# Encoder layer on eight cores: the norm step of the Hyena filters moved behind the second imaginary transform of its unit

## What was changed

In every unit the task `norms` stands behind the task `imag, 2u+1` instead of in front of the unit's `w3`. For TensorE, the three small matmuls of the norm come behind the 8 matmuls of the second imaginary transform. VectorE has no part in the imaginary transforms, ScalarE and GpSimd have none in `norms`; for VectorE the order differs in the last unit alone, where `("split", 1)` now stands ahead of `("norms", 7)`. Nothing else is changed.

```diff
--- before.py
+++ after.py
@@ -268,12 +268,12 @@
             tasks.append(("combine", 2 * u - 1))
         if u == UNITS - 1:
             tasks.append(("split", 0))
-        tasks += [("imag", 2 * u)] + turn[0] + taps[1] + [("norms", u)]
+        tasks += [("imag", 2 * u)] + turn[0] + taps[1]
         if u + 2 < UNITS:
             tasks.append(("w3", u + 2))
         if u == UNITS - 1:
             tasks.append(("split", 1))
-        tasks += [("imag", 2 * u + 1)] + turn[1] + taps[2] + taps[3]
+        tasks += [("imag", 2 * u + 1), ("norms", u)] + turn[1] + taps[2] + taps[3]
         if u + 1 < UNITS:
             tasks.append(("abs", 2 * u + 2))
         tasks += [("real", 2 * u), ("combine", 2 * u)]
```

## The computation

```python
def implicit_filters_fft(L, w1, b1, fr1, w2, b2, fr2, w3):
    ...
    hid = jnp.sin(fr2 * (hid @ w2 + b2))
    h = (hid @ w3).reshape(L, HY_ORDER, 2, HY_WIDTH)
    ...
    h = h * decay[:, None, None, :]
    h = h / (jnp.sum(jnp.abs(h), axis=(0, 2), keepdims=True) + 1e-6)
    hf, hb = h[:, :, 0], h[:, :, 1]
    kfull = jnp.concatenate([hf, jnp.zeros((1, HY_ORDER, HY_WIDTH)), hb[1:][::-1]], axis=0)
    return jnp.fft.rfft(kfull, axis=0)
```

## Baseline

| | |
|---|---|
| time, median of 3 runs | 1035.32 us (1035.0 to 1036.27) |
| profiled execution, its own time | 1037.66 us |
| its span, slowest core | 1035.4 us (cores: 1024.1 to 1035.4) |
| busy in the whole span | PE 603.3 us (58%), DVE 706.1 (68%), ACT 249.0 (24%), POOL 536.4 (52%) |
| 76 to 90 us (a middle unit of the opening), busy of 14.00 us | PE 12.63, DVE 12.00, ACT 10.21, POOL 9.53 |
| 119 to 132 us, busy of 13.00 us | PE 10.44, DVE 10.55, ACT 8.83, POOL 4.71 |
| 132 to 148 us (end of the opening), busy of 16.00 us | PE 12.01, DVE 7.19, ACT 1.70, POOL 9.55 |
| 200 to 500 us, busy of 300.00 us | PE 292.27, DVE 177.89 |
| low half of a piece on DVE (line 146) | 1.906 us mean of 44; 1.19 to 1.23 us around 130 to 137 us |
| VectorE's wait for the last unit's norm sums (line 613) | 0.98 us |

### Its profile

One profiled execution on the slowest core, in us unless ns is written; L12 is line 12 of the kernel. 1 busy time (PEld: TensorE's weight loads), 2 busy tenths in 40 slices (PEclk: granted clock), 3 DMA queues, 4 the chain that ended last, 5 costly groups with the idle time before them and its releaser, 6 DMA issues.

```text
span 1035.4 us, 9113 instructions; the slowest of 8 cores (1024.1 to 1035.4 us)
## 1 busy us (share of the span) xinstructions
PE 603.3 (58%) x2566; PEld 440.0 (42%) x2566; DVE 706.1 (68%) x902; ACT 249.0 (24%) x395; POOL 536.4 (52%) x288
## 2 busy tenths in 40 slices
PE   2999978999999999899988789100000000000004
PEld 0576677888777777688753543000000000000002
DVE  4788744455554467478774755979888787777776
ACT  1577623533434344410012310210101010000000
POOL 2356454433333334256542408585848668769770
PEclk9999988999999999999998899655555555555557
DMA  8546355654444434586439749999999999999995
GB/s 212 129 143 185 134 162 166 203 161 143 144 139 146 162 102 165 183 272 217 159 99 330 270 164 323 320 348 337 336 345 338 326 339 349 330 332 350 334 335 209
DMA packets 50421, 244.27 MB, mean 236 GB/s; under 512 B 6521, under 2 KB 11961, under 8 KB 29700
## 3 DMA queue, kind: packets, MB, share of 16 engines
q0 software_dynamic: 18608, 134.23, 38.0%
q1 hardware_dynamic: 31764, 109.47, 33.3%
HBM read 233.19 MB, written 10.49 MB: 235 GB/s over the span
## 4 chain that ended last, share of the span: by engine, by line
DMA 18%; DVE 10%; issue 10%; POOL 9%; PE 9%; ACT 0%; DVEq 0%; ACTq 0%; POOLq 0%
DMA expert_rows_idft<-peer_v,picks 5%; POOL expert_rows_w_out L1807 3%; DMA expert_rows_x<-peer_u,picks 2%; DMA expert_rows_w_out<-peer_v,picks 2%; PE mixing_acc L1241 2%; DMA expert_rows_idft<-peer_u,picks 2%; DMA expert_rows_x<-peer_v,picks 2%; DMA norm_gain<-peer_u,picks 2%; PE mixing_acc L1252 2%; DMA expert_rows_w_out<-peer_u,picks 2%; POOL expert_rows_x L1807 2%; PE mixing_acc L1345 1%; POOL norm_gain L1807 1%; POOL norm_bias L1807 1%; PE mixing_acc L1405 1%
## 5 line engine op out<-in xcount | busy, mean ns | idle before, releaser
L244 PE MATMUL mixing_acc<-ones_sb 128*128 128x128 f32 x48 | 8.1, 336 | 357.6 <-DVE expert_sums L1864 357.6
L146 POOL TENSOR_TENSOR in_w_split<-raw_weights,in_w_split 128x1024 fp32r<-128x1024 f32 x44 | 112.2, 2551 | 173.3 <-ACT in_w_split L140 173.3
L244 PEld LDWEIGHTS mixing_acc<-ones_sb 128*128 128x128 f32 x48 | 7.5, 243 | 358.6 <-issue 358.4
L892 PE MATMUL in_acc<-h0T_split,in_w_split 128*128 128x512 f32 (+1 forms) x320 | 120.9, 378 | 6.4 <-PEq L295 3.3
L893 PE MATMUL in_acc<-h0T_split,in_w_split 128*128 128x512 f32 (+1 forms) x320 | 120.6, 377 | 0.0
L894 PE MATMUL in_acc<-h0T_split,in_w_split 128*128 128x512 f32 (+1 forms) x320 | 120.6, 377 | 0.0
L146 DVE TENSOR_TENSOR in_w_split<-raw_weights,in_w_split 128x1024 fp32r<-128x1024 f32 x44 | 83.7, 1906 | 49.0 <-ACT in_w_split L140 48.9
L140 ACT ACTIVATE in_w_split<-raw_weights 128x1024 fp32r<-128x1024 f32 x88 | 89.3, 1053 | 26.1 <-DMA raw_weights<-w_in 23.8
L892 PEld LDWEIGHTS in_acc<-h0T_split,in_w_split 128*128 128x128 f32 x320 | 61.1, 191 | 18.5 <-issue 8.0
L525 PE MATMUL filter_spectrum_acc<-taps_sum_difference,filter_dft 128*128 128x256 f32 x256 | 64.8, 403 | 2.5 <-DVE spectrum_piece L625 2.5
L893 PEld LDWEIGHTS in_acc<-h0T_split,in_w_split 128*128 128x128 f32 x320 | 61.1, 191 | 10.2
(11 more groups left out here) (324 smaller groups left out, 1488.6 us busy)
## 6 DMA issues: line engine op xcount, KB each, us to landing
raw_weights<-w_in SPq DMA_DIRECT2D x88, 512.0 KB, 5.4
spectra<-spectrum_piece SPq DMA_DIRECT2D x16, 512.0 KB, 3.4
filter_spectrum<-spectra SPq DMA_DIRECT2D x16, 512.0 KB, 4.9
h<-x SPq DMA_DIRECT2D x4, 1024.0 KB, 13.2
w_out_rows<-w_out SPq DMA_DIRECT2D x4, 1024.0 KB, 7.7
wq_in_Y<-peer_wq SPq DMA_DIRECT2D x4, 1024.0 KB, 15.0
wq_in_w_out<-peer_wq SPq DMA_DIRECT2D x4, 1024.0 KB, 9.2
w_pairs<-f_w SPq DMA_DIRECT2D x8, 256.0 KB, 8.0
```

The costliest lines, as they stand in the source:

```text
L146: engine.tensor_tensor(self.part(i, 1), self.raw[:, i % RAW, :], self.part(i, 0).bitcast(F32), ALU.subtract).then_inc(self.lo_ready[i % 2], 1)
L244: pe.matmul(bank[:, 0:P], ones[:, :], ones[:, :], start=True, stop=True)
L892: pe.matmul(out, hi, xs[:, 0, k, 0:cols], start=k == 0, stop=False)
```

## Measured

New time over old: 1.0086, so slower.

The time went up. The median of 26 runs after the change is 1050.68 us, that of 26 runs of the kernel before 1036.05 us; the ratio of the two is 1.0086 (95% interval 1.0055 to 1.0118). Measured once more beside the kernel before, on one chip and in the same hours, the change gave 1044.08 us against 1037.51 us, ratio 1.0063 (1.0035 to 1.0092). The medians, and in part the ratios too, hold executions in which pairs of neighbouring cores ran for long at a lowered clock, which comes with every kernel here (68 of 224 core spans in the first measurement of the change, 10 of 96 at its repetition, and 18 of 232 of the kernel before beside these), so the 14.6 us between the first two medians are not the change's alone.

A forecast was written before the change was run, and what follows sets the result against it. The prediction took TensorE and VectorE together to bound the opening to about 144 us, each waiting for the other by turns. It summed -1.8 + 0.8 = -1.0 us to 1034.3 us, within 1031.6 to 1037.6.

The forecast's parts named there:

- the charge of 0.8 us: Last unit, VectorE: low half of piece 3, about 1.2 to 1.9 us, ahead of the correction, partly in a 0.98 us wait.
- the strongest other side: Last unit: two small VectorE steps each wait for a GpSimd subtraction, correction 3 to 4 us later, 1037.5 us; slower: chance 0.18.
- widens the hole: Last unit, TensorE: real transforms wait for VectorE's correction until 136.51 us, so moving the transform forward only enlarges the hole behind it.
- TensorE's wait for GpSimd's sum can be saved: Opening, TensorE: 5.6 us in six waits for GpSimd's last addition can be saved, 2.5 us of it in the last unit.
- The gain of 1.8 us in the sum: Units before the last: taps come earlier, 0.3 to 0.6 us in each of five units, 1.5 to 3 us, likeliest 1.8.
- nothing is saved in the last unit by moving the transform: Last unit, TensorE: the moved transform saves 0 us, as the real transforms wait for VectorE's correction.

## Review

### Why the prediction was wrong

**The main cause.** The change is slower because in the last unit of the opening VectorE does the low half of weight piece 3 ahead of the norm. That alone, with every other engine in its old order, made undisturbed cores (those without a long stretch of lowered clock) 4.8 us longer (3.9 to 5.6), of the 6.2 us (5.3 to 7.1) of the whole change. With the whole change on TensorE and VectorE's old order kept they were 2.6 us longer (1.2 to 4.0).

**The step that failed there is the charge of 0.8 us; its mechanism was named, but only as a rival.** The prediction charged 0.8 us for the piece in front of the correction, and put the strongest other side at 1037.5 us: two small VectorE steps that each wait for one of GpSimd's long subtractions, the correction 3 to 4 us later. It came 139.97 - 136.51 = 3.46 us later in the trace. The step that forms the lag-0 row (L607) took 2.55 us beside GpSimd's subtractions, where it had taken 0.94 us ahead of them; the correction itself (L616) took 1.97 us, and 2.14 us before. Before, one of the two small steps fell into GpSimd's 6 us, after the change both do. That is 2.55 - 0.94 = 1.6 us of the delay. The rest, about 2 us, is the piece itself: VectorE waited 0.66 us for ScalarE to make its high half, and its low half took 2.24 us beside GpSimd, where it had taken 1.19 us. The two small steps each read two operands from on-chip memory. The Trainium skill, "SBUF — State Buffer", section "Who interferes with whom", says that such a VectorE instruction and a GpSimd instruction that reads on-chip memory exclude each other, and the later one waits for the earlier to finish; the trace agrees, with the correction, 0.41 us long in the middle unit, at about 2 us each time it falls behind the start of a subtraction. No run took GpSimd's subtractions away, so that it is they that hold VectorE is read from the rows. The term of 0.8 us was mis-sized: with the change in the last unit alone, undisturbed cores were 5.2 us longer (3.9 to 6.3).

**What the rival lacked was the clock.** The rival stopped at 3 to 4 us; the opening ended 6.2 us later. With the transform moved in front of the norm, nothing was left for TensorE to do while VectorE was at it: it sat idle for 6.25 us, the granted clock went from 1.00 to 0.50 (1.2 GHz) near 136 us, and the 16 real matmuls took 6.74 us. With 54 matmuls of constants in that wait they took 3.69 us, and the opening ended 3.0 us sooner, counted from the norm matmuls. The prediction saw that the moved transform "widens the hole" and gave the hole no price. It had also read the 7.11 us of the 24 matmuls before, over three times 1.97, as such a hole. On the core that it read it was mostly the clock, 0.70 as the mean of 132 to 136 us and 0.50 from 134 to 136, behind the wait of 2.52 us for GpSimd. On cores 1 and 5 of the same execution the clock stayed full, and there the hole was, 1.15 us, with the matmuls at 1.97 + 3.69 us. So the transform that was moved away had, on six of eight cores, met the low clock and filled the wait itself.

**"TensorE's wait for GpSimd's sum can be saved" failed.** The prediction started the second imaginary transform at 77.39 us, the moment TensorE is free. It never could start there: the same transform waits for VectorE to have combined the bank's last spectrum, and that ended at 78.81 us. After the change it started at 78.93 us, before it 78.95. The norm step had been standing in a wait that was there anyway; moved, it left the wait (TensorE's waits for the combine rose from 2.5 to 7.1 us) and came 2.7 us later itself, so that VectorE, which was to take the sums up at 80.52 us, stood 1.20 us for them, and the next taps came 0.7 us later, not 0.6 us earlier. The row that shows the transform's start does not show this wait, as the norm step covered it; the wait on `combined` in the code and the end of L625 do. The gain of 1.8 us in the sum was 2.7 us of loss (1.5 to 3.9) when the order was changed in units 0 to 6 alone.

**Of that loss the larger part is the clock again, as far as the runs tell.** The 21 cores with the new order whose clock had stayed full came to the last norm matmuls at 132.9 us in the mean, against 132.5 us with the old order: the later norm step mostly took the place of VectorE's wait for the taps (on core 4 VectorE's waits for taps and for norm sums are 13.6 us together before and 12.3 us after). The 21 whose clock had fallen came there at 135.6 us. Behind the hole of 1.56 us near 78 us the clock fell on 18 of 44 cores (on core 6 of the profiled execution after, it was 0.50 in each us from 80 to 83), and on none of 24 with the old order; on that core the stretch from the transform to the next taps took 84.10 - 79.43 = 4.67 us, on core 4 with the full clock 81.92 - 78.93 = 2.99 us. Windows of the two cores after, first core 6, then core 4:

```profile
80.00:84.00 4.00, 4.00 (x16) 3.29 (x15) 1.10 (x2) 2.93 (x7) 2.96 (x4) 0.57 0.72 210
```

```profile
80.00:84.00 4.00, 4.00 (x21) 2.84 (x20) 2.42 (x7) 3.76 (x9) 2.96 (x4) 1.00 0.82 186
```

With matmuls of constants in the two longest holes no clock fell there on any of eight cores, and undisturbed cores were 1.2 us longer (0.1 to 2.2) instead of 2.7, though these two intervals overlap. The cores don't wait for each other, but the time is that of the slowest of eight, and in each of the six traces with the new order two to five cores had such a fall. The Trainium skill, "TensorE: Matmul & The Clock Gate", section "What's actually happening", has the engine's clock set by how busy it has been, with idle lowering it; the rows agree, 0.50 behind idle and 1.00 where the idle was filled.

**What held.** What the opening loses reaches the end: 4.4 us later at the end of the opening with VectorE's order alone (144.91 against 140.49 us on core 4; 145.0 against 140.4 us as the mean of the eight cores), 4.8 us in the span of the cores. That TensorE bounds the projection (292.27 of 300 us busy) is why. And nothing is saved in the last unit by moving the transform.

**What stays open.** Why a core's clock falls and its neighbour's does not behind the same hole; and the exact share of the later norm step in the middle units' 2.7 us, where the mean starts put it near 0.5 us at the last norm matmuls.

### What to carry to other kernels

An idle time in the profile names the wait that ended last; ahead of moving work into it, list all waits of the instruction that is to go first, as one of them may be hidden behind the very step that is moved away. Where one task list orders all engines, read the diff once for each engine: the step that was moved for TensorE passed another task on VectorE alone, and that was most of the price. And a hole on TensorE can cost twice, by its own length and by the matmuls behind it, which here ran at half the clock (6.74 instead of 3.69 us).

### What the runs showed of the hardware that was not expected

- A hole of 1.56 us was followed by a granted clock of 0.50 on some cores and 1.00 on others of the same execution; with the old order, TensorE's waits of at most 1.0 us from 40 to 128 us were followed by no fall on 24 cores. Behind the longer wait of 2.52 us at the end of the opening the kernel before fell to a lowered clock on six of eight cores.
- Behind the same idle of 2.97 to 2.98 us one core kept the full clock (16 matmuls in 3.69 us) and another had half of it (6.57 us).
- VectorE's step on a single partition (1x256) took 2.55 us beside a GpSimd subtraction of 128x1024, 0.94 us ahead of it; the correction, of the same size, took 1.97 us beside one and 0.41 us in the middle unit. Most of what such a small step took was its neighbour's time.
